# A modulation of six segments: from split products on the tensor engine to sums on the vector engine, two segments ahead and four beside other stages

**Profile.** How to read it: one execution, slowest core, us unless ns; L and a number is a source line. 1 busy time by engine, 2 the same in 40 slices (tenths; PEclk the granted TensorE clock), 3 DMA queues, 4 the chain that set the end, 5 groups by cost and what they waited for, 6 DMA issues and landing times. The chain is left out here.

```text
span 3392.8 us, 37022 instructions
## 1 busy us (share of the span) xinstructions
PE 2551.8 (75%) x12337; PEld 1852.6 (55%) x12337; DVE 2018.8 (60%) x3764; ACT 898.5 (26%) x1120; POOL 1148.3 (34%) x1122
## 2 busy tenths in 40 slices
PE   7878646646647887765755755789898988998898
PEld 6856222222223685722322222379887988997798
DVE  5545766766766553576676676745575553555454
ACT  5333000000000533300000000033464443435443
POOL 2024766666756002466666666600100000000000
PEclk9988878878778888887878877889999998998899
DMA  8517988988889852688988988956525654562364
GB/s 290 163 62 248 346 315 329 340 312 337 333 300 343 280 162 75 224 335 322 352 312 324 356 319 317 346 170 184 161 91 162 185 174 131 171 192 96 103 185 140
DMA packets 448438, 813.43 MB, mean 240 GB/s; under 512 B 27700, under 2 KB 298662, under 8 KB 448326
## 3 DMA queue, kind: packets, MB, share of 16 engines
q0 software_dynamic: 148240, 538.89, 42.1%
q1 hardware_dynamic: 300086, 273.10, 25.9%
HBM read 810.85 MB, written 1.05 MB: 239 GB/s over the span
## 5 line engine op out<-in xcount | busy, mean ns | idle before, releaser
L1391 PE MATMUL ps<-weight_ring,arena 128*128 128x512 f32 x2048 | 965.7, 633 | 606.0 <-PEq L1388 575.8
L1391 PEld LDWEIGHTS ps<-weight_ring,arena 128*128 128x128 f32 x2048 | 411.6, 204 | 1159.9 <-issue 1158.9
L644 POOL DMA_INDIRECT arena<-in_peer_u,expert x512 | 549.3, 1073 | 587.6 <-POOLq L643 430.9
L1937 DVE CUSTOM_DVE_ANT_0 h_ext<-arena,h_ext 128x1024 f32<-128x1024 f32 x512 | 627.4, 1225 | 117.6 <-DVE dots L1937 53.7
L1184 PE MATMUL ps<-hT_hi,ring_lo 128*128 128x256 f32 (+1 forms) x2112 | 606.0, 287 | 0.0
L650 POOL DMA_INDIRECT weight_ring<-in_peer_v,expert x512 | 519.0, 1014 | 156.2 <-issue 144.9
L1668 DVE TENSOR_TENSOR ring_lo<-weight_ring,w_hi 128x3072 fp32r<-128x3072 f32 (+1 forms) x104 | 332.1, 3194 | 253.4 <-DVEq L1667 253.3
L1182 PE MATMUL ps<-hT_hi,w_hi 128*128 128x256 f32 x1536 | 441.2, 287 | 15.1 <-PEq L1408 13.1
L1183 PE MATMUL ps<-hT_lo,w_hi 128*128 128x256 f32 x1536 | 440.3, 287 | 0.0
L1184 PEld LDWEIGHTS ps<-hT_hi,ring_lo 128*128 128x128 f32 (+1 forms) x2112 | 411.3, 195 | 0.0
L1182 PEld LDWEIGHTS ps<-hT_hi,w_hi 128*128 128x128 f32 x1536 | 300.7, 196 | 20.2 <-issue 17.0
(11 more groups left out here) (320 smaller groups left out, 3674.2 us busy)
## 6 DMA issues: line engine op xcount, KB each, us to landing
weight_ring<-in_w_ada SPq DMA_DIRECT2D x32, 1536.0 KB, 7.7
weight_ring<-in_ffn_w_gate SPq DMA_DIRECT2D x88, 512.0 KB, 4.0
weight_ring<-in_ffn_w_up SPq DMA_DIRECT2D x88, 512.0 KB, 5.3
weight_ring<-in_ffn_w_down SPq DMA_DIRECT2D x88, 512.0 KB, 5.8
weight_ring<-in_peer_wq SPq DMA_DIRECT2D x16, 1024.0 KB, 5.5
weight_ring<-in_w_in SPq DMA_DIRECT2D x12, 1024.0 KB, 6.0
weight_ring<-in_rg_w_in SPq DMA_DIRECT2D x12, 896.0 KB, 5.1
weight_ring<-in_w_out SPq DMA_DIRECT2D x8, 1024.0 KB, 4.9
```

Of the source, the lines that this page charges most:

```text
L644: g.indirect_dma_start(u_ring[:, k % U_SLOTS, :], None, A["peer_u"], bass.IndirectOffsetOnAxis(expert[:, p, k:k + 1], 0)).then_inc(u_in[k ...
L1391: ins = mm(ps[:, 2 * t + c, :], diag[:, k, :], v_ring[:, k, c * N:(c + 1) * N], start=False, stop=False, skip_group_check=True)
L1937: v.tensor_tensor_reduce(out=junk, in0=u_ring[:, j, :], in1=h[:, t, :], scale=1.0, scalar=0.0, op0=ALU.mult, op1=ALU.add, accum_out=dots[: ...
```

**Old kernel.**

| what | value |
|---|---|
| median of 3 runs | 3184.84 us (3179.33 to 3193.2) |
| profiled execution, first to last instruction (its span; no other time of it is recorded) | 3392.8 us |
| PE busy in the span | 2551.8 us (75%) |
| DVE busy | 2018.8 us (60%) |
| POOL busy | 1148.3 us (34%) |
| ACT busy | 898.5 us (26%) |
| granted PE clock, mean | 0.873 of full speed |
| data moved | 813.43 MB, 240 GB/s over the span |

**Computes.**

```
mod = silu(c) @ w_ada[l] + b_ada[l]          # c: 1024, w_ada: 1024 x 6144; the same for all tokens
shift1, scale1, gate1, shift2, scale2, gate2 = split(mod, 6)
h = rms_norm(x, norm1_g) * (1 + scale1) + shift1
z = h @ w_in                                  # then attention, short convolution, pooling
x = x + gate1 * (mix @ w_out)
h2 = rms_norm(x, norm2_g) * (1 + scale2) + shift2
x = x + gate2 * peer_ffn(h2)                  # 8 heads: query, best 16 of 128 x 128 keys, gathered rows of u and v
```

**Change tried.** The modulation is no longer a product on PE with split weights. c is loaded so that partition p holds c[8p] to c[8p+7] (`c_cols`), and `w_ada` so that partition p holds the rows 8p to 8p+7. A segment (1024 of the 6144 columns) comes in four pieces of 1 MiB, each with two rows per partition, 4 KiB long. DVE sums them per partition, one multiply-add of 128x1024 per row, in float32 and unsplit; the bias row is added on partition 0 through `bias_pad`, which is zero elsewhere. PE then sums over the partitions and spreads the result by a product with ones (`spread`, two products of 128x512), and ACT copies it out of PSUM; the two scale segments are instead taken from PSUM by DVE (`scaled_gain`).

The order changes too. Before layer 0, only scale 1 (in the first halves of the ring slots) and shift 1 (in the second halves) are summed. The second halves (`ada_in`, `ada_free`) then take the later segments: gate 1 between the low halves of the input projection, scale 2 before and in attention, shift 2 between attention's units (`beside`), gate 2 after attention; and in layer 0's query stage the scale 1 and shift 1 of layer 1. Layer 1's tile 0 is normalised among the last expert rounds of layer 0. POOL's v rows wait for the halves (`ada_over`). The outer loop over layers is written out on each engine. x is loaded by SP instead of POOL, the parameter transposes move behind the sixth block of the input projection, and `window_share` is computed once.

The diff, cut to its core:

```
+        def ada_piece(v):
+            at = v // SLOTS * ADA_PAIR
+            return ring[:, v % SLOTS, at:at + ADA_PAIR].rearrange("p (k n) -> p k n", n=D)
...
+            def segment_bias(l, segment):
+                sp.wait_ge(bias_free, 1)
+                sp.sem_inc(bias_free, -1)
+                sp.dma_start(bias_pad[0:1, :], A["b_ada"][l:l + 1, segment * D:(segment + 1) * D]).then_inc(bias_in, 16)
+            def later_piece(l, segment, q):
+                sp.wait_ge(ada_free[q], 1)
+                sp.sem_inc(ada_free[q], -1)
+                segment_piece(l, segment, q, SLOTS + q)
...
+            segment_piece(0, SCALE1, 0, 0)
+            segment_bias(0, SCALE1)
+            for q in range(1, ADA_PAIRS):
+                segment_piece(0, SCALE1, q, q)
+            sp.dma_start(x[:], A["x"].rearrange("o (t p) d -> p (o t) d", p=P)).then_inc(x_loaded, 16)
+            for q in range(ADA_PAIRS):
+                segment_piece(0, SHIFT1, q, SLOTS + q)
+            load_gain(0, "norm1_g", gain_pre, pre_in, pre_free)
+            segment_bias(0, SHIFT1)
...
+                for u in range(SLOTS):
+                    load_in(u)
+                segment_bias(l, GATE1)
+                for q in range(ADA_PAIRS):
+                    later_piece(l, GATE1, q)
...
+                segment_bias(l, SCALE2)
+                for q in range(ADA_PAIRS):
+                    load_in(SLOTS + q)
+                    later_piece(l, SCALE2, q)
+                segment_bias(l, SHIFT2)
                 for u in range(4):
                     load(u, [(0, P, 2, D, w_out[:, 2 * u:2 * u + 2, :])], plain_in)
+                    later_piece(l, SHIFT2, u)
+                segment_bias(l, GATE2)
+                for q in range(ADA_PAIRS):
+                    later_piece(l, GATE2, q)
...
+                for half in range(2):
+                    if l + 1 < DEPTH and half == 1:
+                        segment_bias(l + 1, SCALE1)
+                        for q in range(ADA_PAIRS):
+                            later_piece(l + 1, SCALE1, q)
+                    for u in range(half * SLOTS, half * SLOTS + SLOTS):
+                        load(u, [(0, P, KC, BLK, w_q[:, :, u * BLK:(u + 1) * BLK])])
...
+            def spread(source, bank, give):                       # PE
+                pe.wait_ge(segment_ready, 1)
+                for c in range(2):
+                    ins = mm(ps[:, bank + c, :], ones[:], source[:, c * N:(c + 1) * N], start=True, stop=True)
+                ins.then_inc(give, 1)
...
+            def segment_part(q, place, target, free):             # DVE
+                for k in range(2):
+                    before = bias_pad[:] if q == 0 and k == 0 else target
+                    ins = v.scalar_tensor_tensor(target, piece[:, k, :], c_act[:, 2 * q + k:2 * q + k + 1], before, ALU.mult, ALU.add)
+                dve.sem_inc(free[q], 1)
...
+            for q in range(2):
+                later_part(q, gain_post[:])
+            scaled_gain(gain_pre[:], 0, gain_pre[:])
+            for t in range(TILES):
+                later_part(2 + t, gain_post[:])
+                first_scaled(t)
+            take_mod()
+            first_shifted(0)
+            for l in range(DEPTH):
+                if l > 0:
+                    first_scaled(1)
+                first_shifted(1)
+                low(0, in_hi, KC * BLK)
+                split_hT(hT_lo1)
+                low(1, in_hi, KC * BLK)
+                low_in(2)
+                later_part(0, mod[:, GATE1, :])
+                low_in(3)
+                later_part(1, mod[:, GATE1, :])
...
+                for q in range(3):
+                    later_part(q, mod[:, SCALE2, :])
+                parts = [(3, SCALE2)] + [(q, SHIFT2) for q in range(ADA_PAIRS)]
+                softmax_rows(False, lambda: later_part(parts[0][0], mod[:, parts.pop(0)[1], :]))
+                for q in range(2):
+                    later_part(q, mod[:, GATE2, :], given)
+                scaled_gain(mod[:, SCALE2, :], 6, gain_post[:])
+                for q in range(2, ADA_PAIRS):
+                    later_part(q, mod[:, GATE2, :], given)
...
                 for u in range(6, 8):
                     low(u, in_hi, KC * BLK)
+                    if more:
+                        later_part(u - 6, junk)
+                if more:
+                    for q in range(2, ADA_PAIRS):
+                        later_part(q, junk)
+                    for q in range(ADA_PAIRS):
+                        later_part(q, gain_post[:], [ada_over] * SLOTS)
+                    scaled_gain(gain_pre[:], 0, gain_pre[:])
...
+                if more:                                          # after tile 0's last gating, ahead of the last two units
+                    take_mod()
+                    first_scaled(0)
+                    first_shifted(0)
```

More of the change, by code:

```diff
@@ new lines, in spread, with high_in @@
+            def spread(target, bank):
+                act.wait_ge(spread_for_act, 1)
+                act.sem_inc(spread_for_act, -1)
+                a.activation(target, ps[:, bank:bank + 2, :].rearrange("p b n -> p (b n)"), ACT.Copy).then_inc(mod_ready, 1)
+            for l in range(DEPTH):
+                def high_in(b):
+                    high(b, in_hi, KC * (IN_CUT[b + 1] - IN_CUT[b]))
+                if l == 0:
+                    act.wait_ge(x_loaded, 16)
+                    norm_x_tile(0)
+                    norm_x_tile(1)
+                    spread(gain_post[:], 2)
+                else:
+                    norm_x_tile(1)
@@ L1714, in pre_norm, with softmax_rows @@
                 dve.sem_inc(dve_steps, -steps.reset())
-            def softmax_rows(second):
+            def softmax_rows(second, beside=None):
                 units = attention_units(second)
@@ L1768, in softmax_rows @@
                 rows(1)
+                if beside is not None:
+                    beside()
                 for u in range(len(units)):
@@ L1772, in softmax_rows @@
                     close(u)
+                    if beside is not None:
+                        beside()
                 dve.sem_inc(dve_steps, -steps.reset())
-            with dve.Fori(0, DEPTH) as l:
+            def segment_part(q, place, target, free):
+                piece = ada_piece(place)
+                if q == 0:
+                    dve.wait_ge(bias_in, 16)
+                    dve.sem_inc(bias_in, -16)
+                given = (slot_in + ada_in)[place]
+                dve.wait_ge(given, 16)
+                dve.sem_inc(given, -16)
+                for k in range(2):
+                    before = bias_pad[:] if q == 0 and k == 0 else target
+                    ins = v.scalar_tensor_tensor(target, piece[:, k, :], c_act[:, 2 * q + k:2 * q + k + 1], before, ALU.mult, ALU.add)
+                    ins.then_inc(dve_steps, 1)
+                    dve.wait_ge(dve_steps, steps.next())
+                    if q == 0 and k == 0:
+                        dve.sem_inc(bias_free, 1)
+                dve.sem_inc(free[q], 1)
+                if q == ADA_PAIRS - 1:
+                    dve.sem_inc(segment_ready, 1)
@@ new lines, in later_part, with scaled_gain, take_mod @@
+            def later_part(q, target, free=ada_free):
+                segment_part(q, SLOTS + q, target, free)
+            def scaled_gain(target, bank, gain):
+                dve.wait_ge(spread_for_dve, 1)
+                dve.sem_inc(spread_for_dve, -1)
+                v.scalar_tensor_tensor(target, ps[:, bank:bank + 2, :].rearrange("p b n -> p (b n)"), 1.0, gain, ALU.add, ALU.mult).then_inc(dve_steps, 1)
+                dve.wait_ge(dve_steps, steps.next())
+            def take_mod():
+                dve.wait_ge(mod_ready, 1)
+                dve.sem_inc(mod_ready, -1)
@@ new lines, in first_scaled, with first_shifted @@
+            def first_scaled(t):
+                scaled(t, gain_pre[:]).then_inc(dve_steps, 1)
+                dve.wait_ge(dve_steps, steps.next())
+            def first_shifted(t):
+                v.tensor_tensor(h[:, t, :], h[:, t, :], gain_post[:], ALU.add).then_inc(h_ready, 1)
+            dve.wait_ge(c_act_ready, 1)
+            dve.sem_inc(c_act_ready, -1)
+            for q in range(ADA_PAIRS):
+                segment_part(q, q, mod[:, GATE1, :], slot_free)
+            dve.wait_ge(tables, 1)
@@ L1980, in _ @@
                 dve.wait_ge(diag_free, 1)
-                for one in slot_free[:SLOTS // 2]:
+                for one in slot_free[:SLOTS // 2] + (ada_free[:SLOTS // 2] if more else []):
                     dve.sem_inc(one, 1)
@@ L1984, in _ @@
                 dve.sem_inc(y_ready, -1)
-                for one in slot_free[SLOTS // 2:]:
+                for one in slot_free[SLOTS // 2:] + (ada_free[SLOTS // 2:] if more else []):
                     dve.sem_inc(one, 1)
-                add_gated(1, 5)
-                fan(dve, acc_read)
+                add_gated(1, GATE2)
                 dve.sem_inc(dve_steps, -steps.reset())
```

289 lines of the change are left out of this document (117 added, 172 removed).

**Estimate beforehand.** Each layer's start was taken as bound by the modulation, the expert rounds by vector without slack. 65 + 103.3 - 16.8 (mixing) - 6 - 5.6 = 139.9 us off the median 3184.84 gives 3045; range 3020 to 3100.

**Outcome.** Faster: a run takes 4.3% less time than it did.

The changed kernel takes 3047.74 us (median of 4 runs, 3041.95 to 3051.51), the kernel before 3182.09 (4 runs, 3178.35 to 3193.2): a ratio of 0.9573, 95% interval 0.955 to 0.9595, or 134.4 us. Predicted were 139.9 us and 3045. The profiled execution of the changed kernel took 3051.51 us, its span is 3049.8; so it was not stretched as the one of before was.

The account below looks back on a forecast made before the run.

Parts of the forecast that it names:

- The two starts: Stretch before each layer's first projection product: 65 us gained in layer 0, 103.3 us in layer 1.
- Carried over unscaled: Savings lie outside the long expert rounds, so they apply unscaled to the median 3184.84 us: 3045; scaled by 0.939, 3053.
- So vector has no slack there.: Expert stretch: GpSimd waits 8.85 and 8.66 us a round for vector, so each microsecond added to vector is paid.
- 5.6 us for tile 0's norm: Layer 0's last expert units: tile 0's norm and shift for layer 1 cost 5.6 us, all paid; 0 to 7.
- I take 0, and 1.0: Input projection, per layer: four gate 1 parts cost 0, parameter transposes on the tensor engine 1.0 us; bounds 1 and 11.5.
- the one on SP's queue: SP's in-order load queue: waits delay no weights, cost 0; one late landing at each of three places, 15 us a layer.
- The crossings: Sums across partitions on the tensor engine: 0.87 us for gate 1's, 2.6 us for three in the output projection.
- Attention, +3.5: Attention, per layer: three scale 2 parts free, five more between units cost 3.5 us; bounds 0 and 10.5.
- Layer 0's query stage, +6: Eight parts and a scaling on vector before the first expert unit put the last dot near 323.5: +6 us; bounds 0 and 22.3.
- The first (parts uncovered): Rival: vector's parts in mixing and query stages are not covered, 80 us in all: 3125, halfway 3085; chance 0.13.
- The second (SP's order, 30 us): Rival: the order of SP's queue, with 40 new waits, delays weights by 30 us: 3075; chance 0.14.
- The third, a landing for every part: Rival: each of 40 later parts costs a landing and itself, 7.5 us, 300 against 168 gained: 3317, slower; chance 0.04.

Follow-up runs that it names:

- the two profiled executions: The kernel before, unchanged, profiled a second time (span 3174.3 us), and the profiled execution of the changed kernel (span 3049.8 us).
- the first execution: The first profile of the unchanged kernel before, which the prediction was read from: span 3392.8 us, against 3174.3 in a second profile.

**Why the prediction was right, and where its steps failed.**

- **The two starts.** Right: 168.3 us predicted, 171.9 between the two profiled executions (167.2 against the execution that the sum used, 64.35 + 102.83). In layer 0 errors cancelled: shift 1's parts began at 29 us and not at 32.5, since the loads came sooner, took 14.8 us and not 13.2, and the crossing of shift 1, on a tensor engine that had stood for 18 us, took 3.75 us at a granted clock of 0.50 and not 1.7. That the modulation alone fills the stretch is wrong by up to 10.3 and 11.2 us, in which the gain loads kept the first weight away; the sum took the whole stretch, so its number did not suffer.

```profile
44.12 3.75 PE L1309 MATMUL ps<-gain_post,ones 128*128 128x512 f32 x4 [18.16 <-PEq L1307]
```

- **Carried over unscaled.** Right, and now shown: the first execution was 222 us longer in the expert stretches and 3.6 shorter elsewhere.
- **"So vector has no slack there."** Wrong, read from a stretched execution; with it the 5.6 us for tile 0's norm.
- **The projection, "I take 0, and 1.0".** The step that failed is the one on SP's queue, whose cost I set at 0. I counted when buffers come free, and not what else stands in the queue: the gain loads, which stand ahead of the projection's last four weights now, as they stood ahead of its first before. 3.7 and 7.5 us of the 6.6 and 8.0.
- **The crossings.** Mis-sized: 1.73 us each, not 0.87; three in the output projection are 5.2, measured 5.3 and 6.6. Only one of the three was taken out by a run; for the others the sum is the argument.
- **Attention, +3.5.** The parts' price was right (2.9 and 3.3). Of the rest, 1.4 and 3.7, layer 1's goes with the clock (0.93 before, 0.73 to 0.76 after), of which I had no term. Layer 0's does not: its clock was 0.74 before and 0.73 without the parts; 1.4 us lies within the 28.8 to 30.4 that attention without any parts took at 0.72 to 0.74, and stays open. So attention longer by 2 to 5 us, a sign of being right, came in layer 0 (4.3) and not in layer 1 (7.0). The first of the parts took 3.79 us where others take 2.60, while GpSimd's additions beside it took up to 1.99 where others took 1.14; the lock of the Trainium skill (SBUF - State Buffer, Who interferes with whom) would do this, at 1.2 us and not the 2.5 that I had worked out from the earlier trace rows.

```profile
126.90 3.79 DVE L1813 SCALAR_TENSOR_TENSOR arena<-weight_ring,c_act,arena 128x1024 f32<-128x1024 f32 x2
```

```profile
129.69 1.99 POOL L673 TENSOR_TENSOR arena<-arena 128x562 f32<-128x562 f32 x1
```

- **Layer 0's query stage, +6.** Mis-sized: 13.5. I followed vector to the eighth dot. GpSimd's wait is what counts: as GpSimd and the DMA engines have no slack in the rounds, the time by which the gathers start later stays (the stage got 14.2 us shorter, and the expert stretch no longer).
- **The rivals.** The first (parts uncovered) was largely false: where vector's parts cost, it was through someone who waited. The second (SP's order, 30 us) was true in kind, by another mechanism, at 11 us in these executions. The third, a landing for every part, did not come: the parts follow each other with 0.26 us between, and but for the 3.5 us ahead of the first shift 1 part none waited more than 0.7.

**What to carry to other kernels.**

Before a stretch is called bound by an engine, compare the profiled execution with the timed ones; if it is longer, a second profile tells which stage was stretched. When a stage is taken away from the front of a queue, look at the small transfers that stand ahead of the weights, before the change as well as after it. When work moves, follow the signal that it holds back, not only the engine that does it: 14 us of GpSimd's wait cost 13.5; once the wait was gone, 22 us of vector's work cost nothing.

**What the runs showed of the hardware.**

- Two loads of 1280 pieces of 256 bytes in all held a queue at 11 to 23 GB/s for some 16 us, with the DMA engines nearly idle (0.07); the 1 MiB loads beside them ran at 347 to 411.
- GpSimd's gathers followed each other at about 1.05 us with 0.31 between, 665 of 670 us, while the DMA engines were busy to 1.00.
- The same attention code took 25.8 to 30.4 us in kernels that have nothing added to it, at granted clocks of 0.93 to 0.72.
- A float32 product of 128x512 is two records of 0.43 us at the upper clock; on an engine that had stood for 18 us the four of a crossing took 3.75 us, at a granted clock of 0.50.
